# First kind of mixer: conditioning chunks placed later, and a gate's sum and reciprocal placed behind the decay rows

## The diff under test

The four chunks of `ada_w` in each mixer of the first kind are woven among the 9th to 15th projection chunks: they come behind the 10th, 12th, 14th and 15th instead of the 3rd, 6th, 9th and 12th. The `+ 1` and the reciprocal that finish beta = 1 / (1 + exp(-b)) move in VectorE's list from ahead of the softplus and the scans to behind the last of the decay rows. TensorE's transposes now wait for the reciprocal.

```diff
     if kind == "mix1":
-        return weave([("win", l, n) for n in MIX1[:12]], extra) + [("win", l, n) for n in MIX1[12:]] + [("wout", l, k) for k in WOUT1]
+        win = [("win", l, n) for n in MIX1]
+        return win[:8] + weave(win[8:15], extra) + win[15:] + [("wout", l, k) for k in WOUT1]
...
-        k.rv.add(l, y=1, ir=2, cf=1, b=2, gl=2, G=2, M=1, dd=1, o=2, RB=4, ie=1)
+        k.rv.add(l, y=1, ir=2, cf=1, gl=2, G=2, M=1, dd=1, o=2, RB=4, ie=1, b=2)
...
     P = take(k, p, 5)
-    p.wait_ge(*k.rv(l, "ie"))
+    p.wait_ge(*k.rv(l, "b", 1))
     p.wait_ge(*k.ra(l, "B"))
...
     v.tensor_scalar(k.cf[Q01, 1:2], k.cf[Q01, 0:1], -1.0, None, MUL).then_inc(s, 1)
-    v.wait_ge(*ra(l, "b"))
-    v.tensor_scalar(A[Q2, ALL], A[Q2, ALL], 1.0, None, ADD).then_inc(s, 1)
-    v.wait_ge(*rv(l, "b"))
-    v.reciprocal(A[Q2, ALL], A[Q2, ALL]).then_inc(s, 1)
     yield
...
     v.tensor_tensor(B[Q3, ALL], B[Q1, ALL], ir[Q1, ALL], ADD).then_inc(s, 1)
+    v.wait_ge(*ra(l, "b"))
+    v.tensor_scalar(A[Q2, ALL], A[Q2, ALL], 1.0, None, ADD).then_inc(s, 1)
+    v.wait_ge(*rv(l, "b"))
+    v.reciprocal(A[Q2, ALL], A[Q2, ALL]).then_inc(s, 1)
     yield
```

## What the kernel has to compute

```python
for l in range(DEPTH):                       # DEPTH = 2
    mod = (silu(c) @ ada_w[l] + ada_b[l]).reshape(b_, N_SUB, 3, D_MODEL)
    y = swiglu(modulate(x, mod[:, 0, 0], mod[:, 0, 1]), ffn_w13[l, 0], ffn_w2[l, 0])
    x = layer_norm(ALPHA * x + 0.5 * (1 + mod[:, 0, 2]) * y, ...)
    y = token_mixer(modulate(x, mod[:, 1, 0], mod[:, 1, 1]), w_in[l], w_out[l], ...)
    x = layer_norm(ALPHA * x + (1 + mod[:, 1, 2]) * y, ...)
    ...                                      # a second swiglu, then two layers of the second kind
# token_mixer:
    proj = x @ w_in                          # split into q, k, v, gates of three kinds of heads
    g = -exp(gdn_a_log) * softplus(a_a + gdn_dt_bias)
    beta = sigmoid(b_a)
    oa = gated_delta_rule(qa, ka, va, g, beta)       # decays are exp(G_i - G_j), G = cumsum(g)
    ob = moba_attention(...)
    hc = mlstm_chunkwise(...)
    return concatenate([oa, ob, hc]) @ w_out
```

## Baseline

| what | us |
|---|---|
| time before, median of 3 (2067.84 to 2072.1) | 2071.12 |
| profiled execution, span (it has no other time of its own) | 2073.5 |
| PE (TensorE matmul) busy | 1973.9 (95%) |
| DVE (VectorE) busy | 1571.5 (76%) |
| ACT (ScalarE) busy | 1072.6 (52%) |
| chain that ended last: PE / DVE | 74% / 15% |
| ada sums on VectorE, L647, 126 instructions | 165.3 |

### One profiled run, no edit

The page is one execution under the profiler, slowest core; times in us unless marked ns, Lnnn a source line. Parts: engine busy times, 40 slices in busy tenths (PEclk is TensorE's granted clock), DMA queues, the critical chain, the costliest instruction groups (busy, mean ns, idle before and its releaser), DMA issues.

```text
span 2073.5 us, 39403 instructions
## 1 busy us (share of the span) xinstructions
PE 1973.9 (95%) x16808; PEld 1827.5 (88%) x16808; DVE 1571.5 (76%) x2143; ACT 1072.6 (52%) x1516; POOL 269.6 (13%) x237
## 2 busy tenths in 40 slices
PE   7999989989999999989999999898999998989998
PEld 7999879979998998889889989887899897979996
DVE  6698788766887677688676748886798488768874
ACT  4544365455334443554554436665666385646652
POOL 0200022111000200203011001610010016002100
PEclk9999989999999999999999999999999999999999
DMA  9888643335985678443245763333355533324552
GB/s 384 337 326 343 257 163 133 108 119 208 348 343 218 239 292 311 147 169 123 84 168 209 263 224 119 112 139 122 136 210 203 203 125 143 123 102 165 210 198 79
DMA packets 60382, 409.86 MB, mean 198 GB/s; under 512 B 6896, under 2 KB 6896, under 8 KB 13872
## 3 DMA queue, kind: packets, MB, share of 16 engines
q1 hardware_dynamic: 54000, 384.85, 49.9%
q0 software_dynamic: 5920, 22.07, 3.1%
q10 hardware_dynamic: 288, 0.42, 0.1%
HBM read 404.17 MB, written 3.15 MB: 196 GB/s over the span
## 4 chain that ended last, share of the span: by engine, by line
PE 74%; DVE 15%; ACT 4%; POOL 2%; issue 2%; DMA 2%; SPq 0%; DVEq 0%; POOLq 0%; ACTq 0%
PE ps L744 13%; PE ps L745 12%; PE ps L746 12%; PE ps L788 6%; PE ps L789 6%; PE ps L790 6%; DVE l L630 5%; PE ps L1770 2%; PE ps L773 2%; PE ps L775 2%; PE ps L774 2%; DMA w<-in_stream 2%; PE ps L654 1%; ACT h L615 1%; DVE tmp L1006 1%
## 5 line engine op out<-in xcount | busy, mean ns | idle before, releaser
L630 DVE TENSOR_TENSOR l<-w,h 128x2048 fp32r<-128x2048 f32 (+1 forms) x295 | 677.4, 2298 | 147.6 <-ACT h L615 147.3
L615 ACT CAST h<-w 128x2048 fp32r<-128x2048 f32 (+1 forms) x295 | 556.4, 1891 | 338.4 <-PE ps L790 160.2
L744 PE MATMUL ps<-xh,h 128*128 128x256 f32 x2544 | 718.0, 282 | 8.8 <-DVE l L630 7.7
L745 PE MATMUL ps<-xl,h 128*128 128x256 f32 x2544 | 709.1, 279 | 0.0
L746 PE MATMUL ps<-xh,l 128*128 128x256 f32 x2544 | 708.9, 279 | 0.0
L744 PEld LDWEIGHTS ps<-xh,h 128*128 128x128 f32 x2544 | 481.8, 189 | 17.2 <-DVE l L630 9.7
L745 PEld LDWEIGHTS ps<-xl,h 128*128 128x128 f32 x2544 | 481.8, 189 | 2.2 <-issue 2.2
L746 PEld LDWEIGHTS ps<-xh,l 128*128 128x128 f32 x2544 | 483.4, 190 | 0.0
L788 PE MATMUL ps<-h,hh 128*128 128x512 f32 x528 | 207.4, 393 | 0.0
L789 PE MATMUL ps<-l,hh 128*128 128x512 f32 x528 | 205.5, 389 | 0.0
L790 PE MATMUL ps<-h,hl 128*128 128x512 f32 x528 | 205.5, 389 | 0.0
(11 more groups left out here) (426 smaller groups left out, 2954.0 us busy)
## 6 DMA issues: line engine op xcount, KB each, us to landing
w<-in_stream SPq DMA_DIRECT2D x361, 1024.0 KB, 4.9
GB<-in_vec POOLq DMA_DIRECT2D x20, 512.0 KB, 5.9
w<-in_stream SPq DMA_DIRECT2D x8, 512.0 KB, 4.0
gate<-in_vec POOLq DMA_DIRECT2D x6, 512.0 KB, 4.0
memf<-in_memT SPq DMA_DIRECT2D x2, 512.0 KB, 6.0
xf<-in_xT POOLq DMA_DIRECT2D x1, 1024.0 KB, 10.5
kv<-mk POOLq DMA_DIRECT2D x2, 512.0 KB, 4.6
kv<-mv POOLq DMA_DIRECT2D x2, 512.0 KB, 7.5
```

The source lines that it names most:

```text
L615: e.copy(part(k.H, m, z), k.W[n % NW][:, 0:z]).then_inc(k.hi_done, 1)
L630: e.tensor_tensor(part(k.L, m, z), k.W[n % NW][:, 0:z], part(k.H, m, z), SUB).then_inc(k.lo_done, 1)
L744: p.matmul(P[:, 0:T], H[:, r, o], xh[:, r, :], start=r == 0, stop=False)
L745: p.matmul(P[:, 0:T], H[:, r, o], xl[:, r, :], start=False, stop=False)
```

## Expected

TensorE was taken to bound the mixer nearly everywhere, except while waiting for VectorE's decay rows. From 2071.1 us, 2.6 came off for beta's move and 0.5 was added for the ada chunks: 2069.0 us, range 2065.0 to 2072.5.

## Timing with the edit

New time over old: 1.0073, so slower.

The kernel became slower: 2086.03 us (median) against 2071.12, a ratio of 1.0073 with a 95% interval of 1.0051 to 1.0095, about 15 us. One of the five executions of the changed kernel took 3257.98 us at a mean granted clock of 0.555 and is left out of the ratio. The forecast was 2069.0 us. Lines behind the change are one higher than before (L1716 is now L1717).

What follows compares the result with a forecast made beforehand.

Steps and rivals of the forecast that it cites:

- the two later chunks: Ada chunks behind the 14th and 15th projection chunks: 2.60 us each on VectorE, which also serves the heads' solve but has gaps.
- 0.5 us in all for moving the chunks: Estimated loss for both mixers together from the later ada chunks, kept small because VectorE has gaps there.
- The strongest rival of the prediction: Both later chunks delay the solve in full, 10.4 us over two mixers, near 2079; slower by over 0.2% had chance 0.12.
- about 1.3 us remain in each mixer: Transposes behind the decay rows: of 2.70 us won, about 1.3 remain, since they now wait for beta.
- the forecast gain of 2.6 us: Beta's move behind the last decay row: about 1.3 us gained in each of two mixers.
- Beta's own new wait: TensorE's transposes wait for beta, ready 2.7 us after the last row, so they start near 294.35 instead of 295.67.
- A standstill that is shortened: TensorE's wait for VectorE's decay rows, 6.04 and 6.3 us in the two mixers, shrinks one for one with work removed ahead.
- the 2.70 us taken out ahead of the rows: Beta's sum and reciprocal, 283.79 to 286.49 us on VectorE, leave; the rows' spreading can start that much earlier.

## Looking back

### Why the prediction was wrong

The prediction said 2069.0 us, a small gain; the kernel took 2086.03 us instead of 2071.12.

**The main cause.** The use of the ada sums travels with the chunks. With the last ada chunk behind the 15th projection chunk instead of the 12th, VectorE's gate instructions stand in its list just ahead of work that TensorE needs next, and wait there for TensorE's own sum over partitions: 4.20 us and 7.71 us of idle VectorE in the first mixer. TensorE then stands for 2.27 us behind the first, at a PSUM bank that a later VectorE instruction of the same list (`Dk`) empties, and for 1.15 us behind the second. Moving only this use by three chunks, in the kernel before, cost 0.61% (0.32% to 0.90%) and 8.80 us in the two mixers. Taking only VectorE's gate instructions to gaps of its list, in the kernel after, left 0.20% (0.06% to 0.35%) of the 0.73% and 4.10 us of the 12.94 us in the mixers. So about two thirds of the loss, 8.8 us, hang on this place; 6.7 us of it are TensorE's two waits in each of the two mixers, and the rest, about 2 us, is no more than what stretches of low clock add or take between traces. That the queues of VectorE and ScalarE run strictly in order is what the Trainium skill says in "PSUM — Partial Sum Buffer", section "Engine vs sequencer instructions"; the trace agrees: `Dk` ran at 410.21 us, right behind the gate instructions, though VectorE had been idle since 404.95, and with the gate moved to gaps it ran at 405.77 us, ahead of them.

**The step that failed.** The prediction priced the two later chunks as VectorE's busy time for their sums (2.60 us each), saw gaps in VectorE, and charged 0.5 us in all for moving the chunks. With the chunks moved and beta left, the two mixers took 14.98 us longer (427.84 us against 412.86). The prediction put at nothing, without a reason, that the consumer of the finished sums moves with the last chunk: 8.80 us when it moves alone. A consumer that waits for another engine costs by what stands behind it in the list, not by its own 1.1 us.

**The low clock behind the wait.** In the first mixer after the change, TensorE's granted clock from 411 to 418 us was 0.76 on average, as if 3.4 us of it had run at 1.2 GHz and the rest at 2.4, and with the gate moved to gaps it was 1.00 over the matching stretch (the windows view, us of the span; busy time and count of each engine, then PEclk):

```profile
411.00:418.00 7.00, 6.63 (x62) 6.34 (x64) 2.73 (x6) 0.43 (x2) 0.00 (x0) 0.76 0.00 0
```

```profile
412.00:419.00 7.00, 7.00 (x83) 6.68 (x82) 5.48 (x8) 0.91 (x3) 0.00 (x0) 1.00 0.18 49
```

62 matmuls ran in the 7 us where 83 ran with the gate moved. From the first L675 to the same transpose at the mixer's end TensorE took 29.91 us after the change (408.08 to 437.99) and 24.77 us with the gate moved (408.98 to 433.75): 5.14 us, of which 3.42 us are the two waits and the remaining 1.7 us fit the slow stretch. The slow stretch is no fixed part of the wait's price, though: TensorE stood for the same 2.27 us in the second mixer after the change and in both mixers of the kernel that moves this use alone, and the clock behind it was 1.00 in all three (1014 to 1024 us; 409.90 to 416.90 and 1011 to 1018 us).

**The late sums.** The strongest rival of the prediction, that the two later chunks delay the solve in full, 10.4 us and a time near 2079, had the direction and not the cause. The moved chunks themselves cost 4.10 us in both mixers together by the kernel with the gate in gaps, and 6.18 us by the two kernels that leave beta (427.84 us with the chunks moved, 421.66 us with only the gate's place moved), one trace each. Two longer waits of TensorE are there in every kernel with the moved chunks and in none without: 1.1 us more at a PSUM bank that VectorE's `AO` empties, and 0.9 us for `Ub`, in each mixer. The first comes behind the sum of the first moved chunk (323.40 us; VectorE has no gap from there to `AO`), for which the prediction charged nothing; that this sum causes it is argued, not tested by itself.

**Beta.** The step "about 1.3 us remain in each mixer" held for the start of the transposes in the first mixer (1.27 us earlier with beta alone moved) and not in the second (0.79 us later), and as a gain in time it is not shown: with beta alone the kernel took 2070.52 us against 2071.52, a ratio of 1.0006 (0.9985 to 1.0026), whose interval holds the forecast gain of 2.6 us (0.9987) as well as none, and the two mixers took 413.45 us against 412.86. With the chunks moved, the mixers were 2.04 us shorter with beta's move than without it (425.80 us against 427.84), one trace each. Beta's own new wait, 0.73 us in each mixer, is there with beta alone moved too, without a loss, and so is not the cause. The tile that follows runs at a low clock for a time that differs between traces of the same code: in the first mixer it took 3.38 us in the trace before and 4.81 us in the trace of the kernel that moves the gate alone, which has beta where it was. Whether 1 us per mixer would show behind a steady clock stays open.

### What to carry to other kernels

When a piece of work is moved in an interleaved schedule, list every instruction whose place is derived from it, and price each wait by what stands behind it on its own engine: here the gate instructions, 1.1 us for each half, cost about 4.4 us in each mixer, because the engine they waited for needed the next item in the same list. Put an instruction that waits for a slow partner where its engine would be idle anyway, and check what its buffer blocks if it comes too late: one chunk too far back, the wait came again at the output projection, 7.66 us. A standstill that is shortened is worth its length only if what follows runs as before: here the tile behind it took 5.46 us instead of 3.38 in one trace.

### What the runs showed of the hardware

VectorE and GpSimd stood in each other's way at the start of each mixer, and this shifted the sum for beta. GpSimd in the trace before:

```profile
277.74 2.39 POOL L1072 TENSOR_TENSOR x<-R,GB 128x1024 f32<-128x1024 f32 x1
280.28 4.26 POOL L1075 TENSOR_TENSOR x<-x,GB 128x1024 f32<-128x1024 f32 x1
```

GpSimd's second instruction ends at 284.54 us. VectorE's `l` at 278.15 us took 4.13 us, where others of its shape took 2.28, and GpSimd's at 280.28 took 4.26 where others took 2.39: each is longer by about what the other had still to run. Beta's `+ 1` at 283.79 took 0.89 us, to just behind 284.54; at its new place, with GpSimd idle, it took 0.28. Its neighbour `gl` then met GpSimd in its place and took 1.14 us instead of 0.42. So of the 2.70 us taken out ahead of the rows, only about 2 were won, and beta at its new place cost 2.0 instead of 2.6. That VectorE and GpSimd share a pair of ports to the SBUF, held by one instruction for its whole length, is what the Trainium skill says in "SBUF — State Buffer", section "Who interferes with whom"; these durations agree with it.
